# Norm statistics with tokens on partitions, two u units moved into the norm stage, convolution taps from PSUM, and no GpSimd arithmetic in three stages

## Chip, cores and metric

One Trainium2 chip, 8 of its cores. All cores run the same program on their own data (six hold latent tokens, two hold context tokens). The metric is the device time of the slowest core, in microseconds, median of the runs shown.

## What is computed

One layer of a diffusion backbone. The part that the change touches, cut from the reference:

```python
h = _rmsnorm(x, norm1_g) * (1.0 + scale1) + shift1          # scale1, shift1 = silu(c) @ w_ada + b_ada
proj = h @ w_in
q, k, v, u_hy, gates = jnp.split(proj, SPLITS, axis=-1)
# hyena: a short convolution of u_hy over three tokens, then FFT convolutions
u = xp[:, :-2] * w[0] + xp[:, 1:-1] * w[1] + xp[:, 2:] * w[2] + b
...
merged = g_attn * (o_attn @ w_br_attn) + g_hy * (o_hy @ w_br_hy)
x = x + gate1 * (merged @ w_out)
h2 = _rmsnorm(x, norm2_g) * (1.0 + scale2) + shift2
x = x + gate2 * (jnp.square(jax.nn.relu(h2 @ w_up)) @ w_down)
```

## The kernel before

Products are made in about fp32 precision from three fp32r matmuls: every operand is split in an upper part (hi, rounded by a ScalarE copy) and a lower part (lo = value - hi), and `products` (L100 to L104) issues hi*hi, hi*lo and lo*hi. For the 172 tokens that a core owns (174 with the convolution's edges), `products_beside` (L107 to L114) multiplies hi by both parts at once (8 matmuls of 348 or 344 columns, L111) and lo by hi (8 matmuls, L113), and leaves two halves that are added later.

A weight *unit* is a block of 128 x 8 x 128 values (512 KB). It is loaded by SyncE (`weights_load`, L121), copied to hi by ScalarE (`weights_upper`, L133) and made into lo by GpSimd (`weights_lower`, L138). There are RAW = 2 buffers of raw units and SLOTS = 4 of split ones, so the load of unit j waits until the lower part of unit j-2 is made, and ScalarE splits three units ahead (AHEAD = 3).

The program is a row of stages, each with one instruction list per engine and a barrier at its end. A wait is on a semaphore, and each engine works its list in order. The stages:

- norm (`stage_start`, from L143): loads x (8 blocks, 128 features on partitions x 1198 tokens), squares it on ScalarE (L304), sums the squares over features by a matmul with an all-ones matrix (L259; the sum then stands on every partition for 1198 tokens), makes 1/root on that (ScalarE L325, VectorE reciprocal L397), makes scale1 on TensorE (L266, 8 blocks of 8 one-column matmuls) and shift1 on VectorE (L369, dot products of 1024), scales x (L401, three of eight rows on GpSimd at L234), applies scale and shift (L426) and splits the result h into hi (ScalarE L334) and lo (VectorE L418, every third row GpSimd L241). TensorE also makes the two layers of a small filter network (L254). No weight product with h happens here.
- inputs (`stage_inputs`, from L442): 36 units. Eight "u" units (48 matmuls of 512 columns, over all 1024 tokens) stand every fourth or fifth place, between 28 "own" units (q, x2, gates; 16 matmuls, over the core's own tokens). VectorE multiplies a finished u bank by a mask into an SBUF buffer with padding (L655), ScalarE weighs the middle tap (L590), VectorE the left and right tap (L661, L668), GpSimd multiplies the folded result by the mask again (L517), TensorE transposes it (L553), ScalarE moves it (L598) and GpSimd's queue stores it (L522). One `folded` and one `conv` buffer exist. VectorE also adds the halves of the own units (L686) and makes 32 dot products of the modulation (L646), one per unit, whose rows SyncE loads (L492, two buffers) between the unit loads.
- attention, filters, hyena: not touched.
- tail (`stage_tail`, from L1845): 84 units in one row: for 8 outputs an attention product (8 blocks) and a hyena product (4 blocks), then 8 "out", 32 "up" and 8 "down" outputs (the last of 32 blocks, 4 units each). Two units of three get their lower part from GpSimd (L1918), every third from VectorE (`by_dve`, L2037). VectorE adds the halves of each output (L2053), applies gates (L2062 to L2068) or squared ReLU (L2078) and makes the lower part of the next operand (L2085, L2088). The "out" products need all of m_lo, the "down" products u_lo. SLOTS = 10, 7 PSUM banks.

VectorE's list in the tail is, for each end of an output: the adds of that output, the lower part of the previous output, then the weight units that ScalarE was given at the previous end.

## Time and profile before

| | us |
|---|---|
| runs (device time, slowest core) | 1198.04, 1202.57, 1213.32; median 1202.57 |
| profiled execution: its own time | 1198.64 |
| its span, slowest core (5) | 1196.9 |
| norm, 0 to 102.3 | 102.3 |
| inputs, until the first attention matmul at 307.45 | 205 |
| attention, filters, hyena, until about 950 | 643 |
| tail | 247 |

The profile is of the slowest core. The times of its rows count from the first instruction of the span; the span leaves 1.7 us of the execution's own time outside. PE is TensorE's matmul, PEld its weight load, DVE is VectorE, ACT ScalarE, POOL GpSimd, SP SyncE; a "q" behind a name is that engine's queue. L and a number is a line of the kernel. Names read out<-in.

### The profile page before, as it was taken

The page shows a single profiled execution, that of the slowest core. Times are in us where ns is not written, and L with a number is a line of the kernel's source. Part 1 is how long each engine was busy: PE and PEld are TensorE (multiplying, and loading weights), DVE is VectorE, ACT ScalarE, POOL GpSimd, SP SyncE. Part 2 cuts the span into 40 slices and gives each one's busy share as a digit, 9 for nine tenths or more (in the row PEclk, how much of TensorE's full clock was granted, in tenths as well). Part 3 has the DMA queues.
Part 4 walks back from the last instruction along what each step waited for, and adds up shares of the span by engine and source line. Part 5 has one row for each costly group of instructions (what it writes and reads, how often), then busy time and mean ns, then how long its engine had stood idle before and what let it go on. Part 6 is the DMA issues. An engine that isn't in the chain of part 4 may idle for free. (4 is left out here: it accounts for less than half of the span.)

```text
span 1196.9 us, 14600 instructions; the slowest of 8 cores (1175.9 to 1196.9 us)
## 1 busy us (share of the span) xinstructions
PE 983.0 (82%) x5550; PEld 860.7 (72%) x5550; DVE 747.3 (62%) x976; ACT 392.0 (33%) x638; POOL 415.6 (35%) x248
## 2 busy tenths in 40 slices
PE   6805997896799999999984577599989784699796
PEld 2704886796688888888773455388867784699796
DVE  4595778776155456464446663475676497699852
ACT  4322332444123233242221233311111254555550
POOL 0074676776100000000003544033123275477880
PEclk9756999798799999999756778788978886899899
DMA  8723666675522112211302249788658485466650
GB/s 257 212 71 116 211 206 205 216 242 176 182 54 71 46 58 62 79 41 36 123 1 79 88 153 288 245 247 247 194 157 287 171 281 161 128 199 207 213 193 24
DMA packets 58972, 186.29 MB, mean 156 GB/s; under 512 B 8342, under 2 KB 14456, under 8 KB 58264
## 3 DMA queue, kind: packets, MB, share of 16 engines
q1 hardware_dynamic: 47656, 143.56, 38.4%
q0 software_dynamic: 11248, 41.80, 11.4%
q8 instruction: 45, 0.74, 0.3%
q14 instruction: 23, 0.19, 0.0%
HBM read 162.25 MB, written 18.19 MB: 151 GB/s over the span
## 5 line engine op out<-in xcount | busy, mean ns | idle before, releaser
L1918 POOL TENSOR_TENSOR tl_wlo<-hy_raw,tl_whi 128x1024 fp32r<-128x1024 f32 x56 | 151.6, 2730 | 81.3 <-ACT tl_whi L1985 81.2
L140 POOL TENSOR_TENSOR sequence_wlo<-sequence_raw,sequence_whi 128x1024 fp32r<-128x1024 f32 x39 | 105.5, 2712 | 109.3 <-ACT sequence_whi L135 108.3
L1366 POOL DMA_DIRECT2D fi_tab<-in_filt_tab x18 | 10.0, 569 | 354.0 <-POOLq L94 331.2
L135 ACT ACTIVATE sequence_whi<-sequence_raw 128x1024 fp32r<-128x1024 f32 x52 | 54.7, 1058 | 147.8 <-DMA sequence_raw<-in_w_inputs 125.2
L1113 DVE TENSOR_REDUCE at_nmax<-at_s 86x1 f32<-86x1280 f32 x32 | 46.3, 1482 | 77.2 <-PE at_s L978 77.2
L1985 ACT ACTIVATE tl_whi<-hy_raw 128x1024 fp32r<-128x1024 f32 x84 | 87.4, 1051 | 15.6 <-PE tl_b L113 14.4
L102 PE MATMUL ip_u<-sequence_hhi,sequence_whi 128*128 128x512 f32 x128 | 54.7, 427 | 39.8 <-PEq L94 39.8
L1619 POOL DMA_DIRECT2D hy_tab<-in_hy_tab x48 | 25.9, 541 | 141.1 <-PE hy_b L104 115.8
L646 DVE SCALAR_TENSOR_TENSOR ip_prod<-ip_wa,all_silu 128x1024 f32<-128x1024 f32 x32 | 68.1, 2129 | 2.0 <-DMA ip_wa<-in_w_adaT 2.0
L102 PE MATMUL at_proj<-sequence_whi,sequence_hhi 128*128 128x256 f32 x224 | 65.5, 292 | 4.0 <-DVE at_v L1147 4.0
L1057 ACT ACTIVATE at_e<-at_s,at_nmax 86x1280 f32<-86x1280 f32 x32 | 42.3, 1322 | 72.1 <-DVE at_nmax L1113 72.1
L104 PE MATMUL at_proj<-sequence_whi,sequence_hlo 128*128 128x256 f32 x224 | 63.3, 283 | 0.0
L103 PE MATMUL at_proj<-sequence_wlo,sequence_hhi 128*128 128x256 f32 x224 | 63.3, 283 | 0.0
L102 PEld LDWEIGHTS ip_u<-sequence_hhi,sequence_whi 128*128 128x128 f32 x128 | 26.8, 210 | 45.1 <-issue 39.8
L102 PE MATMUL fi_b<-fi_xhi,fi_tab 128*128 128x512 f32 x68 | 31.6, 465 | 30.1 <-POOL fi_xlo L1377 14.7
L111 PE MATMUL ip_o<-own_x,sequence_whi 128*128 128x348 f32 x224 | 44.2, 342 | 13.8 <-DVE ip_gates L686 6.1
L111 PE MATMUL tl_b<-tl_uop,tl_whi 128*128 128x344 f32 x256 | 47.9, 330 | 8.3 <-DVE tl_uop L2088 8.3
L111 PE MATMUL tl_b<-tl_hop,tl_whi 128*128 128x344 f32 x256 | 47.7, 330 | 7.8 <-DVE tl_hop L2092 7.8
L103 PE MATMUL ip_u<-sequence_hlo,sequence_whi 128*128 128x512 f32 x128 | 53.8, 420 | 0.0
L104 PE MATMUL ip_u<-sequence_hhi,sequence_wlo 128*128 128x512 f32 x128 | 53.7, 420 | 0.0
L2053 DVE TENSOR_TENSOR tl_other<-tl_b,tl_other 128x172 f32<-128x172 f32 x64 | 21.2, 331 | 49.1 <-ACT tl_other L1992 48.9
L1377 POOL TENSOR_TENSOR fi_xlo<-fi_eo,fi_xhi 128x512 fp32r<-128x512 f32 x34 | 43.6, 1315 | 20.8 <-ACT fi_xhi L1443 20.8
(284 smaller groups left out, 2833.6 us busy)
## 6 DMA issues: line engine op xcount, KB each, us to landing
hy_raw<-in_w_tail SPq DMA_DIRECT2D x84, 512.0 KB, 4.7
hy_tab<-in_hy_tab POOLq DMA_DIRECT2D x48, 512.0 KB, 4.8
sequence_raw<-in_w_inputs SPq DMA_DIRECT2D x36, 512.0 KB, 4.9
ip_wa<-in_w_adaT SPq DMA_DIRECT2D x32, 512.0 KB, 5.5
sequence_raw<-in_w_kv SPq DMA_DIRECT2D x16, 512.0 KB, 4.2
fi_tab<-in_filt_tab POOLq DMA_DIRECT2D x16, 512.0 KB, 7.2
s_spec<-fi_ob SPq DMA_DIRECT2D x28, 256.0 KB, 2.2
hy_spec<-s_spec SPq DMA_DIRECT2D x14, 512.0 KB, 5.0
```

The costliest lines, as they stand in the source:

```text
L102: pe.matmul(out, w_hi, x_hi, start=first, stop=False)
L103: pe.matmul(out, w_hi, x_lo, start=False, stop=False)
L104: return pe.matmul(out, w_lo, x_hi, start=False, stop=last)
L111: pe.matmul(out[:, 0:2], w, x[k], start=first and k == 0, stop=False)
L135: act.activation(g.w_hi[:, j % SLOTS], g.raw[j % RAW][:], ACT.Copy).then_inc(g.hi_done, 1)
L140: pool.tensor_tensor(g.w_lo[:, j % SLOTS], g.raw[j % RAW][:], g.w_hi[:, j % SLOTS], ALU.subtract).then_inc(g.lo_done, 1)
L646: dve.scalar_tensor_tensor(out=prod[:], in0=wa[n % AB][:], scalar=1.0, in1=g.silu[:], op0=ALU.mult, op1=ALU.mult, accum_out=g.mod[:, at:at ...
L1057: act.activation(out[0:QT], scores[m][0:QT, 0:KEYS], ACT.Exp, bias=nmax[0:QT, m:m + 1], accum_out=total[0:QT, u % 2:u % 2 + 1]).then_inc(e ...
L1113: dve.tensor_reduce(nmax[0:QT, m:m + 1], scores[m][0:QT, 0:KEYS], AX.X, ALU.max, negate=True).then_inc(maxed[m], 1)
L1377: pool.tensor_tensor(x_lo[:, x], src, x_hi[:, x], ALU.subtract).then_inc(split_lo, 1)
L1918: pool.tensor_tensor(w_lo[j % SLOTS][:], raw[j % RAW][:], w_hi[j % SLOTS][:], ALU.subtract).then_inc(lo_done, 1)
L1985: act.activation(w_hi[j % SLOTS][:], raw[j % RAW][:], ACT.Copy).then_inc(hi_done, 1)
```

## The change

- Norm: the sums of squares are made with the squared block as the stationary operand and one column of ones, so that tokens stand on partitions (10 tiles of up to 128 tokens, one column each). Variance, root and reciprocal are then on 128 x 10 values; ten matmuls (`rows`) spread the result over the partitions again, and ScalarE copies it out. The sixteen 512 KB blocks for scale1 and shift1 have a place each, laid over h, so that SyncE loads them without waits. Scale and 1/root are applied in one instruction (`norm`), the shift in ScalarE's hi and VectorE's lo instruction. After four scale blocks TensorE goes on with row k of the first two u units as soon as h_lo(k) is there (`first_units`), with the other four scale blocks between.
- Inputs: starts with unit 2; four own units stand between u units. The taps read the u banks in PSUM, with weights that are zeroed for tokens past 256 on context cores (`cw_in`); mask, padding and the GpSimd multiply are gone; `conv` and `folded` are doubled; three buffers for the dot products, which are dealt out by `MODS`.
- Norm, inputs and tail: GpSimd computes no lower part or product any more (two memsets and the identity stay), VectorE does all of it; GpSimd's queue issues DMAs only.

```diff
+        scale_rows = [0, KD, 1, KD + 1, 4, 5, 6]
+        ws = [st.over(f"ws{n}", h_at + scale_rows[n] * row, [P, KD, P]) for n in range(KD - 1)]
+        ws.append(st.over("ws7", g.w_hi_at + (SLOTS - 1) * row, [P, KD, P]))
+        shift_rows = [2, KD + 2, 3, KD + 3]
+        wa = [st.over(f"wa{n}", h_at + shift_rows[n] * row, [P, D]) for n in range(HALF)]
+        wa += [st.sb(f"wa{n}", [P, D]) for n in range(HALF, KD)]
...
-            for j in range(RAW):
-                weights_lower(pool, g, j)
-            pool.wait_ge(rstd, len(CHUNKS))
-            for k in POOL_ROWS:
-                pool.tensor_tensor(x[k][:], x[k][:], r[:], ALU.mult).then_inc(normed_pool, 1)
-            pool.wait_ge(f_out, 16)
-            n = 0
-            for k in range(KD):
-                if by_pool(k):
-                    pool.wait_ge(h_h, k + 1)
-                    for hi, lo, cols in parts(k):
-                        ins = pool.tensor_tensor(lo, x[k][:, cols], hi, ALU.subtract)
-                    ins.then_inc(h_l_pool, 1)
-                    n += 1
-            pool.wait_ge(h_l_pool, n)
+            pool.wait_ge(net_h, 2 * len(NET))
+            pool.dma_start(g.net, f[:]).then_inc(f_out, 16)
...
             def token_sum(k):
+
                 pe.wait_ge(squared, k + 1)
-                for i, (at, m) in enumerate(CHUNKS):
-                    mm = pe.matmul(sum_bank[i][:, 0:m], g.ones[:], sq[k % 2][:, at:at + m], start=k == 0, stop=k == KD - 1)
+                for t, (at, m) in enumerate(TILES):
+                    mm = pe.matmul(sum_bank[0:m, t * KD + k:t * KD + k + 1], sq[k % 2][:, at:at + m], g.ones[:, 0:1],
+                                   start=True, stop=True)
...
+            def rows():
+
+                pe.wait_ge(rstd, 1)
+                for t, (at, m) in enumerate(TILES):
+                    mm = pe.matmul(row_bank[:, at:at + m], rt[0:m, t:t + 1].to_broadcast([m, P]), g.ident[0:m, 0:m],
+                                   start=True, stop=True)
+                    if t % 4 == 3 or t == len(TILES) - 1:
+                        mm.then_inc(rows_mm, 1)
+
+            def first_units(k):
+                pe.wait_ge(h_l, k + 1)
+                for n in range(2):
+                    for c in range(2):
+                        at = slice(512 * c, 512 * (c + 1))
+                        products(pe, g.u_bank[n][:, at], g.w_hi[:, n, k], g.w_lo[:, n, k], h_hi[:, k, at], h_lo[:, k, at],
+                                 k == 0, k == KD - 1)
...
+            pe.wait_ge(var, 1)
+            pe.wait_ge(done, 2)
+            rows()
+            for n in range(HALF):
                 scale_unit(n)
+            pe.wait_ge(rows_out, 3)
+            pe.wait_ge(net_pre, 2 * len(NET))
+            pe.wait_ge(g.lo_done, 2)
+            first_units(0)
+            for n in range(HALF, KD - 2):
+                scale_unit(n)
+            first_units(1)
+            for n in range(KD - 2, KD):
+                scale_unit(n)
+            for k in range(2, KD):
+                first_units(k)
...
+            def upper_h(k):
+                act.wait_ge(scaled, k + 1)
+                act.wait_ge(shifted, k + 1)
+                for hi, _, cols in parts(k):
+                    ins = act.activation(hi, x[k][:, cols], ACT.Identity, bias=g.mod[:, SHIFT1 + k:SHIFT1 + k + 1])
+                ins.then_inc(h_h, 1)
...
             act.wait_ge(fb_done, 1)
             for i in range(2):
                 pre(0, i)
-            act.wait_ge(cond_in, 48)
-            act.activation(prod, g.silu[:], ACT.Sigmoid).then_inc(sig, 1)
-            act.activation(silu[:], cond[:], ACT.Sigmoid).then_inc(sig, 1)
             square(0)
+            for i in range(2):
+                sine(0, i)
             square(1)
             for i in range(2):
-                sine(0, i)
-            for i in range(2):
                 pre(1, i)
-            for k in range(2, KD):
+            for k in range(2, 5):
                 square(k)
-            act.wait_ge(done, 3)
-            act.activation(lam_x[:], lam_s[:], ACT.Exp).then_inc(lam_e, 1)
             for i in range(2):
                 sine(1, i)
+            for k in range(5, KD):
+                square(k)
+            act.wait_ge(cond_in, 32)
+            act.activation(silu[:], cond[:], ACT.Sigmoid).then_inc(sig, 1)
+            act.wait_ge(rows_in, 16)
+            act.activation(prod, g.silu[:], ACT.Sigmoid).then_inc(sig, 1)
             act.wait_ge(var, 1)
-            act.activation(r[:], r[:], ACT.Sqrt).then_inc(std, 1)
+            act.activation(rt[:], rt[:], ACT.Sqrt).then_inc(std, 1)
+            for i, (at, m) in enumerate(ROW_BANKS):
+                act.wait_ge(rows_mm, i + 1)
+                act.activation(r[:, at:at + m], row_bank[:, at:at + m], ACT.Copy).then_inc(rows_out, 1)
             for j in range(RAW):
...
+            def scales(half):
+                dve.wait_ge(scale_mm, (half + 1) * HALF)
+                at = slice(half * HALF, (half + 1) * HALF)
+                bank = row_bank if half else sum_bank
+                dve.wait_ge(above_done, 1)
+                step(dve.tensor_tensor(g.a1[:, at], bank[:, MOD_AT:MOD_AT + HALF], above[:, at], ALU.add))
+                dve.tensor_tensor(g.a1[:, at], g.a1[:, at], g.n1[:, at], ALU.mult).then_inc(scale_done, 1)
+                dve.wait_ge(scale_done, half + 1)
+
+            def norm(k):
+                dve.scalar_tensor_tensor(out=x[k][:], in0=x[k][:], scalar=g.a1[:, k:k + 1], in1=r[:], op0=ALU.mult,
+                                         op1=ALU.mult).then_inc(scaled, 1)
+
+            def lower_h(k):
+                dve.wait_ge(h_h, k + 1)
+                for hi, lo, cols in parts(k):
+                    ins = dve.scalar_tensor_tensor(out=lo, in0=x[k][:, cols], scalar=g.mod[:, SHIFT1 + k:SHIFT1 + k + 1],
+                                                   in1=hi, op0=ALU.add, op1=ALU.subtract)
+                ins.then_inc(h_l, 1)
...
+            dve.wait_ge(summed, KD)
+            last = TILES[-1][1]
+            full = len(TILES) - 1
+            dve.tensor_reduce(rt[:, 0:full], sum_bank[:, 0:full * KD].rearrange("p (t k) -> p t k", k=KD), AX.X, ALU.add)
+            step(dve.tensor_reduce(rt[0:last, full:], sum_bank[0:last, full * KD:MOD_AT], AX.X, ALU.add))
+            dve.tensor_scalar(rt[:], rt[:], 1.0 / D, EPS, ALU.mult, ALU.add).then_inc(var, 1)
+            dve.wait_ge(std, 1)
+            dve.reciprocal(rt[:], rt[:]).then_inc(rstd, 1)
+            dve.wait_ge(sig, 2)
             step(dve.tensor_tensor(g.silu[:], g.silu[:], prod, ALU.mult))
-            for n in range(KD // 2):
-                modulation(n)
-            dve.wait_ge(summed, KD)
-            for i, (at, m) in enumerate(CHUNKS):
-                ins = dve.tensor_scalar(r[:, at:at + m], sum_bank[i][:, 0:m], 1.0 / D, EPS, ALU.mult, ALU.add)
-            ins.then_inc(var, 1)
-            for n in range(KD // 2, KD):
-                modulation(n)
-                if n - KD // 2 < len(CHUNKS):
-                    at, m = CHUNKS[n - KD // 2]
-                    dve.wait_ge(std, 1)
-                    dve.reciprocal(r[:, at:at + m], r[:, at:at + m]).then_inc(rstd, 1)
-            dve.wait_ge(rstd, len(CHUNKS))
-            for k in range(KD):
-                if k not in POOL_ROWS:
-                    dve.tensor_tensor(x[k][:], x[k][:], r[:], ALU.mult).then_inc(normed, 1)
+            dve.wait_ge(rows_out, 3)
+            scales(0)
+            norm(0)
+            norm(1)
+            weights_lower(dve, g, 0)
+            norm(2)
+            shift(0)
+            weights_lower(dve, g, 1)
+            norm(3)
+            shift(1)
+            lower_h(0)
+            shift(2)
+            lower_h(1)
+            scales(1)
+            dve.wait_ge(f_out, 16)
+            for k in range(2, KD):
+                if k + 2 < KD:
+                    norm(k + 2)
+                if k + 1 < KD:
+                    shift(k + 1)
+                lower_h(k)
+            weights_lower(dve, g, RAW)
...
-    for n in range(U_ALL):
+    own, out = iter(OWN_UNITS), [("u", n) for n in range(IN_START)]
+    for n in range(IN_START, U_ALL):
+        out += [next(own) for _ in range(4)]
         out.append(("u", n))
-        out += [next(own) for _ in range(3 + n % 2)]
-    return out
+    return out + list(own)
...
+    MODS = {}
+    left = REST
+    for j in range(IN_START, N):
+        some = min(left, 2 if UNITS[j][0] == "u" else 0 if UNITS[j - 1][0] == "u" else 1)
+        MODS[j] = range(REST - left, REST - left + some)
+        left -= some
+    MODS[N - 1] = range(MODS[N - 1].start, REST)
...
+                if n >= 2:
+                    act.wait_ge(conv_done, n - 1)
+                u = g.u_bank[n % 2]
+                for w, cols in ((cw, slice(0, CTX)), (cw_in, slice(CTX, L))):
+                    ins = act.activation(conv[n % 2][:, cols], u[:, cols], ACT.Identity, scale=w[:, n, 1:2],
+                                         bias=w[:, n, 3:4])
+                ins.then_inc(middle, 1)
...
+            for j in range(IN_START, N + 2):
+                last, at = UNITS[j - 1] if j <= N else (None, None)
+                if last == "u" and at >= IN_START:
+                    if j < N:
+                        upper(j + AHEAD)
...
-            def evacuate_u(n):
-                dve.wait_ge(unit_mm, U_AT[n] + 1)
+            def weigh(n):
+
+                u, c, to = g.u_bank[n % 2], conv[n % 2], folded[n % 2]
+                half = L // 2
+                dve.wait_ge(middle, n + 1)
+                for w, a, b in ((cw, 1, CTX), (cw_in, CTX, L)):
+                    ins = dve.scalar_tensor_tensor(out=c[:, a:b], in0=u[:, a - 1:b - 1], scalar=w[:, n, 0:1], in1=c[:, a:b],
+                                                   op0=ALU.mult, op1=ALU.add)
+                ins.then_inc(left_done, 1)
+                dve.wait_ge(left_done, n + 1)
...
+                dve.tensor_copy(to[:, half:half + 1], c[:, L - 1:L])
+                dve.scalar_tensor_tensor(out=to[:, L - 1:half:-1], in0=u[:, half + 1:L], scalar=cw_in[:, n, 2:3],
+                                         in1=c[:, half:L - 1], op0=ALU.mult, op1=ALU.add).then_inc(conv_done, 1)
...
+            for j in range(IN_START, N + 2):
+                last, at = UNITS[j - 1] if j <= N else (None, None)
+                if last and last != "u":
+                    add_parts(j - 1)
+                if j < N:
+                    weights_lower(dve, g, j + AHEAD)
+                if last == "u" and at >= IN_START:
+                    weigh(at)
+                if j - 2 >= IN_START and UNITS[j - 2][0] == "x2":
                     own_weigh(UNITS[j - 2][1])
-                for x in ada:
+                for x in MODS.get(j, ()):
...
-            for j in range(N):
-                if not by_dve(j):
-                    pool.wait_ge(hi_done, j + 1)
-                    pool.tensor_tensor(w_lo[j % SLOTS][:], raw[j % RAW][:], w_hi[j % SLOTS][:], ALU.subtract
-                                       ).then_inc(lo_done, 1)
...
-                if by_dve(j):
-                    lower(j)
+                lower(j)
...
-                waiting = [j for j in split_after[b] if by_dve(j)]
+                waiting = split_after[b]
```

## Rows read from the trace of the kernel before

**Rows 1.** Cores: span and mean granted TensorE clock
```profile
core 5: 1196.9 us, clock 0.855
```

**Rows 2.** Busy time by stage: stretch, length, engines with instructions, clock, DMA, GB/s
```profile
102.30:300.00 197.70, 173.85 (x895) 154.56 (x896) 143.81 (x168) 68.35 (x109) 129.87 (x55) 0.88 0.65 209
...
1035.00:1186.00 151.00, 142.38 (x1033) 142.11 (x1034) 108.82 (x129) 74.20 (x132) 100.92 (x37) 0.97 0.54 168
```

**Rows 3.** Timeline of VectorE, up: start, length, instruction
```profile
1071.99 0.32 DVE L2053 TENSOR_TENSOR tl_other<-tl_b,tl_other 128x172 f32<-128x172 f32 x1
...
1072.85 0.33 DVE L2053 TENSOR_TENSOR tl_other<-tl_b,tl_other 128x172 f32<-128x172 f32 x1
...
1073.72 1.22 DVE L2037 TENSOR_TENSOR tl_wlo<-hy_raw,tl_whi 128x1024 fp32r<-128x1024 f32 x1
1074.86 0.33 DVE L2053 TENSOR_TENSOR tl_other<-tl_b,tl_other 128x172 f32<-128x172 f32 x1
1075.22 2.17 DVE L2078 SCALAR_TENSOR_TENSOR tl_u<-tl_other 128x172 f32<-128x172 f32 x1
1077.31 2.53 DVE L2088 TENSOR_TENSOR tl_uop<-tl_u,tl_uop 128x172 fp32r<-128x172 f32 x1
1079.77 0.32 DVE L2053 TENSOR_TENSOR tl_other<-tl_b,tl_other 128x172 f32<-128x172 f32 x1
```

**Rows 4.** Timeline of TensorE in the tail
```profile
1003.18 2.63 PE L111 MATMUL tl_b<-tl_mop,tl_whi 128*128 128x344 f32 x8 [19.40 <-DVE tl_mop L2085]
...
1069.20 1.45 PE L111 MATMUL tl_b<-tl_hop,tl_whi 128*128 128x344 f32 x8
...
1071.36 1.45 PE L111 MATMUL tl_b<-tl_hop,tl_whi 128*128 128x344 f32 x8
...
1120.98 2.63 PE L111 MATMUL tl_b<-tl_uop,tl_whi 128*128 128x344 f32 x8 [8.30 <-DVE tl_uop L2088]
```

**Rows 5.** Timeline of VectorE in the tail, before up
```profile
957.44 0.34 DVE L2053 TENSOR_TENSOR tl_other<-tl_b,tl_other 128x172 f32<-128x172 f32 x1 [1.43 <-ACT tl_other L1992]
...
969.95 0.33 DVE L2053 TENSOR_TENSOR tl_other<-tl_b,tl_other 128x172 f32<-128x172 f32 x1
...
971.81 1.22 DVE L2037 TENSOR_TENSOR tl_wlo<-hy_raw,tl_whi 128x1024 fp32r<-128x1024 f32 x1
...
1025.03 1.49 DVE L2072 SCALAR_TENSOR_TENSOR tl_x<-tl_other,all_mod,tl_x 128x172 f32<-128x172 f32 x1
```

**Rows 6.** Busy time, two stretches of norm (columns as Rows 2)
```profile
31.50:45.00 13.50, 13.49 (x85) 10.54 (x83) 3.56 (x7) 7.62 (x8) 0.00 (x0) 1.00 0.59 199
45.00:64.00 19.00, 14.29 (x64) 13.95 (x64) 16.06 (x18) 2.35 (x3) 0.34 (x1) 0.51 0.90 268
```

**Rows 7.** Timeline of TensorE in norm
```profile
43.15 1.84 PE L266 MATMUL no_mod<-no_silu,no_ws 128*128 128x1 f32 x16
45.60 3.57 PE L266 MATMUL no_mod<-no_silu,no_ws 128*128 128x1 f32 x16 [0.61 <-DMA no_ws<-in_w_scale]
```

**Rows 8.** Timeline of TensorE in inputs: own units between two u units
```profile
116.04 1.60 PE L111 MATMUL ip_o<-own_x,sequence_whi 128*128 128x348 f32 x8
...
123.46 0.42 PE L102 MATMUL ip_u<-sequence_hhi,sequence_whi 128*128 128x512 f32 x1
```

**Rows 9.** Timeline of VectorE: the second u unit is done
```profile
135.50 1.29 DVE L655 TENSOR_TENSOR ip_pad<-ip_u,ip_mask 128x512 f32<-128x512 f32 x2 [4.02 <-PE ip_u L104]
```

**Rows 10.** Groups by line, inputs: busy us, mean ns, idle before
```profile
L140 POOL TENSOR_TENSOR sequence_wlo<-sequence_raw,sequence_whi 128x1024 fp32r<-128x1024 f32 x37 | 98.9, 2682 | 47.1 <-ACT sequence_whi L135 46.2 <-POOLq L94 0.8
L646 DVE SCALAR_TENSOR_TENSOR ip_prod<-ip_wa,all_silu 128x1024 f32<-128x1024 f32 x32 | 68.1, 2129 | 2.0 <-DMA ip_wa<-in_w_adaT 2.0
```

**Rows 11.** DMA issues: KB each, median us from issue to landing
```profile
sequence_raw<-in_w_inputs SPq DMA_DIRECT2D x36, 512.0 KB, 4.9
```

**Rows 12.** Timeline, end of inputs and start of attention
```profile
298.02 0.33 SPq L509 DMA_DIRECT2D s_gates<-ip_gates  x1
...
307.45 0.77 PE L102 MATMUL at_s<-sequence_hhi,sequence_whi 128*128 128x512 f32 x1 [6.88 <-PEq L94]
```

More of the change, by code:

```diff
@@ L423, in _ @@
-            for k in range(KD):
-                if k in POOL_ROWS:
-                    dve.wait_ge(normed_pool, k - POOL_ROWS[0] + 1)
-                dve.tensor_scalar(x[k][:], x[k][:], g.a1[:, k:k + 1], g.mod[:, SHIFT1 + k:SHIFT1 + k + 1], ALU.mult, ALU.add
-                                  ).then_inc(h_done, 1)
-                if k >= 2 and not by_pool(k - 2):
-                    lower(k - 2)
-            for k in (KD - 2, KD - 1):
-                if not by_pool(k):
-                    lower(k)
```

357 lines of the change are left out of this document (154 added, 203 removed).

## The prediction, made before the result was known

> **What bounds the kernel now.** First the cores: core 5 ends last [rows 1]. The sum is made on it and against the profiled execution's own 1198.64 us (span 1196.9 and 1.7 around it); the median of the runs, 1202.57, is 3.9 above. Then the busy time by stage: the change touches norm, inputs and tail, some 554 us; the 643 between are taken as unchanged. Norm is the first 102.3 us, and no product with h is in it. In inputs TensorE has 174 of 198 us, in up and down 142 of 151 [rows 2]. So TensorE is the floor of inputs and of the tail, and what can be won there is its idle time.
>
> The timeline of VectorE tells where that comes from. With GpSimd computing, an add or product of 172 elements takes 2.17 and 2.53 us (1075.22, 1077.31); the add behind them, at 1079.77, 0.32 [rows 3]. VectorE waits for GpSimd's instruction. That is what TensorE waits for: 19.4 us ahead of the "out" products, 8.3 in "down", each followed by eight matmuls at 2.63 us where 1.28 is usual (the next group starts 2.16 after the last) [rows 4].
>
> **Tail.** Removed: 56 lower parts on GpSimd. Added: 56 on VectorE. One there takes 1.14 us start to start (1073.72 to 1074.86), and the add, the squared ReLU and the lower part of an "up" output take 0.86 without GpSimd (1071.99 to 1072.85) [rows 3]. So VectorE needs 1.14 + 0.86 = 2.00 us per unit, and TensorE 2.16 [rows 4]. Before, three units took 7.78 us (1071.99 to 1079.77), 2.59 each: VectorE fell behind by the banks' depth and "down" waited. After, it keeps up by 0.16 per unit; the 8.3 us and the 1.35 of slow start go: -9.7. Cover lost: if each unit cost VectorE 0.3 more, "up" would again be VectorE's, at 2.30, and 4.5 us come back.
>
> Attention and hyena products: 16 outputs, in 8 pairs. A pair costs VectorE 1.86 without GpSimd (969.95 to 971.81) [rows 5], in all 14.9. By the order of the list, 17 lower parts (units 4 to 20) stand ahead of the last m_lo: 17 x 1.14 = 19.4. Together 34.3 from the first gather at 957.44 [rows 5]: 991.7, plus 0.6 of waits, 992.3. "Out" started at 1003.18 [rows 4], so -10.9. TensorE's 12 units (25.9) hide under it. The last "out" product's update (L2072) takes what the same kind takes uncontended, 0.4, and not 1.49 us [rows 5], on the path into the second norm: -1.1. Tail: -21.7, bounds -5 (waits in VectorE's list take back 0.3 per unit in "up" and 12 us ahead of "out") and -27 ("out" follows on TensorE's work at once but for 5 us).
>
> **Norm.** Work for TensorE changes shape. Sums of squares were 8 x 6 wide instructions; now 8 x 10 one-column matmuls with a 128-column load each. The nearest row is the scale block: 8 such matmuls in 3.57 us at the low clock, 1.84 at the high [rows 7]. Which holds: from 31.5 to 45, wide sums between them, the granted clock is 1.00 (2.4 GHz); from 45 to 64, with nothing but one-column matmuls, 0.51 (1.2 GHz) [rows 6]. Nearly everything up to 87 us is of that kind now, so I take the low one: a block's sum is 10/8 x 3.57 = 4.46. The first can start when its square is made, about 11.2; eight take 35.7, the second network layer and its hand-over some 6: 53 us. Variance, root, reciprocal on ten columns: 2; `rows`, ten small matmuls, and the last copy: 5, so 60 (before, 1/root was done at 60.2). But four scale blocks stand behind `rows`: 4 x 3.57 = 14.3, so scale1 is there at 74.
>
> From there VectorE: four norms at 1.35 (1.22 per 1024 elements, scaled to 1198), two lower parts 2.3, two shifts 3.0, to the first h_lo at 86.5; a second shift and h_lo, 89.5. Then it waits in `scales(1)` for the last four scale blocks, which TensorE makes between rows 0 and 1 of the first units: 5 + 5 (at mixed clock) + 4 + 5 from 86.5: about 105. What is left for VectorE: 4 norms 5.4, 5 shifts 7.1, 6 h_lo 9.0, 21.5 in sum, so 127; the last row's 12 matmuls, a lower part and the barrier: norm ends at 131.5 instead of 102.3. That is +29, with two u units done. Bounds: 122 (high clock all through) and 140 (low all through).
>
> DMA hides: 16 blocks and 8 rows of x and two units, 14.5 MB, at the 268 GB/s of 45 to 64 [rows 6] are in by 55 to 60.
>
> **Inputs.** Left: 6 u and 28 own units. A u unit took 12.0 us (123.46 to 135.50) [rows 8, 9]; at the slightly higher clock of other stretches 10.9; I take 11.7. Three own units took 7.42 (116.04 to 123.46) [rows 8], 2.47 each; 2.16 in the tail [rows 4]; 2.35 taken. Transposes 1.4. A period of u and four own is 11.7 + 9.4 + 1.4 = 22.5. Supply within it: a unit's way is 4.9 us of landing [rows 11], 0.5, a copy 1.06 and the lower part, which falls from 2.68 on GpSimd [rows 10] to 1.14; two are under way, so 3.8 to 4.6 per unit with waits in line. While a u unit runs, three split and two raw ones gather, and the four own units behind it live on these. So the period is TensorE's. At the start that store is missing: units 4, 5 and 6 come at the supply's pace and the taps of u 0 and 1 stand ahead on ScalarE and VectorE; about 32 until the first u unit is done. Then five periods, 112.5, and the last four own units with one transpose 10.8: 155.3. From the last own unit to attention 7: the gates' store, issued at 298.02, stood 9.4 ahead of 307.45 [rows 12], and u 7 is now turned two units earlier. Attention starts at 131.5 + 155.3 + 7 = 293.8, before at 307.45: -13.6.
>
> VectorE's load: 36 lower parts 41, 32 dots 41 (1.3 each uncontended; their mean was 2.13 beside GpSimd [rows 10]), taps 8 x 3.0, own adds and q 27: 133 of 155. Reading taps from PSUM isn't shown for these lines; bounds per u unit 2.6 (as from SBUF) and 4.0, 11 us over all, hidden while VectorE has 20 us to spare, and on the path if not. The removed mask multiply of VectorE (1.29 for a pair [rows 9]) gives back what the split of the taps at token 256 adds.
>
> Sum: 1198.64 - 13.6 - 21.7 = 1163.3. Forecast 1163; its own range 1150 to 1178.
>
> **Rivals.**
>
> A, the high clock in norm. For: 2.4 GHz was held from 31.5 to 45 with half the work one-column [rows 6]. Against: the next stretch. It gives 8 x 2.3 for the sums, then limited by ScalarE's squares (-12), 1.84 per early scale block (-7), and -4 later: 1140.
>
> The Trainium skill's page "TensorE: Matmul & The Clock Gate" (Part 1, What's actually happening) says that the throttled state is the default and activity releases it. Back-to-back one-column matmuls are activity, and by that reading rival A is what comes; the granted 0.51 of 45 to 64 us speaks against it for this shape.
>
> B, the pace per unit stays. Inputs took 197.7 us for 36 units [rows 2], 5.5 each, paced by the loads in their longer part. If landings grow (67 blocks of 512 KB in less time, and norm's pause gone), 34 units at 5.5 are 187, attention starts at 325.5: +18, total 1195. For: two raw buffers only, DMA busy 0.65 already [rows 2]. Against: 1.5 us less in each round.
>
> C, VectorE becomes the bound, the slower side. Its list is strictly in order, and a lower part that waits for a load holds up the adds, taps and dots behind it. If it keeps the 54 us that it idled in inputs (197.7 less 143.8, rows 2) on top of 133 of work, attention starts at 131.5 + 187 + 7 = 325.5, +18; and the tail stays at its bound, -5. Total 1198.6 + 18 - 5 = 1212, slower than before. It decides from where VectorE is over nine tenths busy in inputs while TensorE waits for lower parts.
>
> **Numbers.** Forecast 0.50, A 0.12, B 0.20, C 0.13, something not listed 0.05. A 2% difference, about what a measurement can tell here, is 24 us: faster is below 1178.5. The forecast gives nearly all of its half, A all, B a little: 0.65. Slower (above 1226.6) only in C's far end: 0.05. Within 2%: 0.30. The range for eight in ten, 1138 to 1200, leaves out C and some of either end.
>
> **What would show it.** Norm ends at 125 to 138, VectorE idle 12 to 18 us ahead of the second `scales`, one-column matmuls at 0.22 us an instruction and granted clock near 0.5 until the first u row. Attention's first matmul at 285 to 305. No VectorE instruction of 172 columns over 0.5 us in the tail; "out" starts some 40 us after the tail's first matmul, not 50; no wait in "down". Wrong if norm ends past 140, if the u period is over 25 us, if TensorE's wait ahead of "out" stays near 19, or if VectorE is fully busy in inputs.

## The result and the profile after

The changed kernel takes 1214.8 us (median of 20 runs, beside 1198.4 for the kernel before, 20 runs too): ratio 1.0133, 95% interval 1.0111 to 1.0155. It is slower, by less than 2%. The forecast was 1163, the range 1138 to 1200. The profiled execution took 1213.18 us, and its slowest core is core 5 again.

Windows of core 5 in the kernel after: stretch, its length, busy us of TensorE, its weight loads, VectorE, ScalarE and GpSimd, granted clock, DMA share, GB/s.

```profile
31.00:45.00 14.00, 14.00 (x69) 13.91 (x69) 0.00 (x0) 6.11 (x7) 0.70 (x1) 1.00 1.00 323
...
124.00:342.00 218.00, 158.23 (x803) 143.94 (x801) 122.20 (x210) 70.57 (x118) 8.86 (x12) 0.82 0.58 194
```

Inputs lasts 218 us, and TensorE stands still in 60 of them. VectorE is busy in 122, 56%, so it isn't the bound. DMA carries 194 GB/s where the stretch of norm above it shows 323, so it isn't the bound either. With room on every engine and on the DMA, what is left to suspect is the order of work, and the waits say which. First those of TensorE, ScalarE and VectorE between 124 and 342 (line waited at, releaser: us in total, times, longest), then SyncE's own, from 120 to 345:

```profile
ACT sequence_whi L135 <- DMA sequence_raw<-in_w_inputs: 121.8, 26, 10.8
DVE sequence_wlo L140 <- ACT sequence_whi L135: 80.7, 21, 10.4
...
PE ip_o L111 <- DVE ip_gates L740: 24.3, 4, 10.7
```

```profile
SPq L556 <- DVE ip_prod L706: 146.8, 29, 11.4
...
SPq L130 <- DVE sequence_wlo L140: 25.3, 10, 6.7
```

ScalarE waits for raw blocks of weights, which would point at the DMA. The second view points elsewhere: SyncE, which issues those loads, spends 146.8 us at another load, the one of a modulation block (L556). It waits there for the VectorE dot (L706) that frees the block's buffer, and the unit loads stand behind it. In the kernel before the same wait is there, smaller:

```profile
SPq L130 <- POOL sequence_wlo L140: 97.0, 31, 5.2
SPq L492 <- DVE ip_prod L646: 57.2, 24, 7.1
```

One turn of it in the kernel after, timeline of SyncE, then of the other engines around it:

```profile
300.37 0.44 SPq L130 DMA_DIRECT2D sequence_raw<-in_w_inputs  x1
302.52 7.30 SPq L556 DMA_DIRECT2D ip_wa<-in_w_adaT  x2
309.86 0.96 SPq L130 DMA_DIRECT2D sequence_raw<-in_w_inputs  x2
```

```profile
306.00 1.06 ACT L135 ACTIVATE sequence_whi<-sequence_raw 128x1024 fp32r<-128x1024 f32 x1 [5.49 <-DMA sequence_raw<-in_w_inputs]
...
307.10 1.23 DVE L140 TENSOR_TENSOR sequence_wlo<-sequence_raw,sequence_whi 128x1024 fp32r<-128x1024 f32 x1 [4.35 <-ACT sequence_whi L135]
...
308.24 1.22 DVE L706 SCALAR_TENSOR_TENSOR ip_prod<-ip_wa,all_silu 128x1024 f32<-128x1024 f32 x1
```

A unit load is issued at 300.37. The next things in SyncE's list are two modulation loads, each of which needs a dot. The dot for the second is queued in VectorE's list behind the lower part (307.10) of the very unit just being loaded. So the load lands (306.0), is split, the dot runs, and only then, at 309.86, goes the next unit load. For 9.5 us (300.37 to 309.86) SyncE issued no further unit load, though the second raw buffer came free with the lower part that VectorE made from 300.13 to 301.36. All this lay under a u unit of 12 us (302.6 to 314.6), the time in which the store for the four own units should fill. The Trainium skill, "DMA: Bandwidth & Descriptors", section "Anatomy of one DMA — SWDGE (gpsimd) path", says that DMA engines don't wait on semaphores, and that any such wait happens on the issuing sequencer ahead of dispatch. The rows agree for SyncE: its two modulation loads, with the wait between them, fill 7.30 us, and the unit load comes right behind.

The tail is as forecast. TensorE's timeline, the start of the "out" products and of "down", and VectorE's in "up":

```profile
1029.26 2.63 PE L111 MATMUL tl_b<-tl_mop,tl_whi 128*128 128x344 f32 x8 [11.44 <-DVE tl_mop L2127]
```

```profile
1129.62 1.02 PE L113 MATMUL tl_b<-tl_hop,tl_wlo 128*128 128x172 f32 x8
1130.48 1.45 PE L111 MATMUL tl_b<-tl_uop,tl_whi 128*128 128x344 f32 x8
```

```profile
1088.83 1.22 DVE L2079 TENSOR_TENSOR tl_wlo<-hy_raw,tl_whi 128x1024 fp32r<-128x1024 f32 x1
1090.11 0.34 DVE L2095 TENSOR_TENSOR tl_other<-tl_b,tl_other 128x172 f32<-128x172 f32 x1
1090.48 0.34 DVE L2120 SCALAR_TENSOR_TENSOR tl_u<-tl_other 128x172 f32<-128x172 f32 x1
1090.74 0.33 DVE L2130 TENSOR_TENSOR tl_uop<-tl_u,tl_uop 128x172 fp32r<-128x172 f32 x1
1090.98 1.22 DVE L2079 TENSOR_TENSOR tl_wlo<-hy_raw,tl_whi 128x1024 fp32r<-128x1024 f32 x1
```

"Down" follows on "up" without a gap, as before; what is gone is the wait of 8.30 us three groups into "down", and the slow group behind it [rows 4]. A unit of "up" costs VectorE 2.15 us (1088.83 to 1090.98), with the squared ReLU (L2120) at 0.34 where 2.17 stood and the lower part of its output (L2130) at 0.33 where 2.53 stood [rows 3]. "Out" starts 40.3 us after the tail's first matmul at 988.97; before it was 50.4 (952.75 to 1003.18).

### The profile page after: what moved, and what is told of

Same layout as the page of the kernel before. It is cut to its first block and busy times, and to the rows that moved or that the text cites. A ratio compares the mean times of both kernels' runs of the same rounds, so it can differ in the third digit from the quotient of the medians.

```text
span 1211.4 us, 14847 instructions; the slowest of 8 cores (1195.5 to 1211.4 us)
## 1 busy us (share of the span) xinstructions
PE 1008.0 (83%) x5682; PEld 894.2 (74%) x5682; DVE 687.8 (57%) x1087; ACT 395.3 (33%) x648; POOL 110.9 (9%) x137
## 3 DMA queue, kind: packets, MB, share of 16 engines
q0 software_dynamic: 11392, 42.32, 11.1%
## 5 line engine op out<-in xcount | busy, mean ns | idle before, releaser
L140 DVE TENSOR_TENSOR sequence_wlo<-sequence_raw,sequence_whi 128x1024 fp32r<-128x1024 f32 x52 | 63.3, 1222 | 97.7 <-ACT sequence_whi L135 97.7
L2079 DVE TENSOR_TENSOR tl_wlo<-hy_raw,tl_whi 128x1024 fp32r<-128x1024 f32 x84 | 101.2, 1220 | 7.2 <-ACT tl_whi L2027 7.2
L135 ACT ACTIVATE sequence_whi<-sequence_raw 128x1024 fp32r<-128x1024 f32 x52 | 54.6, 1057 | 141.2 <-DMA sequence_raw<-in_w_inputs 121.8
L111 PEld LDWEIGHTS ip_o<-own_x,sequence_whi 128*128 128x128 f32 x224 | 44.9, 236 | 50.3 <-issue 38.2
L102 PE MATMUL own_u<-sequence_hhi,sequence_whi 128*128 128x512 f32 x128 | 55.4, 433 | 19.3 <-DVE own_x L432 19.3
L103 PE MATMUL own_u<-sequence_hlo,sequence_whi 128*128 128x512 f32 x128 | 54.0, 422 | 0.0
L104 PE MATMUL own_u<-sequence_hhi,sequence_wlo 128*128 128x512 f32 x128 | 53.9, 421 | 0.0
L1049 PE MATMUL at_turn<-at_diag,at_e 86*128 86x86 f32 x320 | 47.1, 302 | 3.2 <-ACT at_aT L1120 2.8
L1049 PEld LDWEIGHTS at_turn<-at_diag,at_e 86*128 86x128 f32 x320 | 45.3, 217 | 5.9 <-ACT at_aT L1120 3.6
L1059 PE MATMUL at_turn<-at_aT,at_v 128*128 128x86 f32 x320 | 45.9, 308 | 2.5 <-ACT at_aT L1120 2.5
L1059 PEld LDWEIGHTS at_turn<-at_aT,at_v 128*128 128x128 f32 x320 | 45.0, 224 | 3.8 <-ACT at_aT L1120 3.3
```

Source lines behind the costliest of these rows:

```text
L102: pe.matmul(out, w_hi, x_hi, start=first, stop=False)
L103: pe.matmul(out, w_hi, x_lo, start=False, stop=False)
L104: return pe.matmul(out, w_lo, x_hi, start=False, stop=last)
L111: pe.matmul(out[:, 0:2], w, x[k], start=first and k == 0, stop=False)
L135: act.activation(g.w_hi[:, j % SLOTS], g.raw[j % RAW][:], ACT.Copy).then_inc(g.hi_done, 1)
L140: pool.tensor_tensor(g.w_lo[:, j % SLOTS], g.raw[j % RAW][:], g.w_hi[:, j % SLOTS], ALU.subtract).then_inc(g.lo_done, 1)
```

## The experiments

All ratios are to the kernel before on the same chip (medians of 1189 to 1200 us there). "Attention" is the time of its first matmul on the profiled core: 307.4 before, 342.2 after. The profiled core isn't the same in every run, and cores differ, so where it matters the text gives all eight: 298.8 to 308.5 before, 335.3 to 344.7 after. Theory Q is the ring just read. P is a pace set by the two raw buffers and the landing, V is VectorE's work.

**Late modulation loads.** SyncE's list only:

```diff
-                at = j - RAW
-                while loaded < REST and (at >= N or loaded < min(REST, MODS[at].stop + 1)):
+                at = j - RAW - 1
+                while loaded < REST and at >= IN_START and (at >= N or loaded < MODS[at].stop):
```

> The kernel after, with only SyncE's list in inputs changed: the load of a modulation block stands three unit loads behind instead of two, and none is fetched ahead of its step. Same loads, same dots, same order on every other engine. Theory Q (one in-order queue): the profile after has SyncE 146.8 us at the modulation load, waiting for the dot that frees its buffer, and the dot stands behind the lower part of a unit whose load was just issued, so one unit load is under way where two could be. If that is it, SyncE's wait for the dots falls below 20 us, attention's first matmul comes at 298 to 312 instead of 342.2, and the total is 30 to 44 us below the kernel after (1170 to 1185). Rival P (two raw buffers, landing and two conversions set a pace per unit, whatever the order): the wait only moves to the unit load, attention at 335 or later, total within 6 us of after. Rival V (VectorE's work): no change either, and VectorE over 80% busy in inputs.

Ratio 0.9939 (0.9912 to 0.9966), against 1.0133: two lines of order are worth 1.9%, some 23 us. The wait at the modulation loads fell from 146.8 to 2.7 us, and attention starts at 315.6, 26.6 earlier. The eight cores have it at 306.4 to 317.2: four lie inside Q's window of 298 to 312, four up to 5 us behind it. Core 5, the one read in the kernel after, has 308.5 instead of 342.2, though on another chip. A period (from one u unit to the next) is 24.8 us with one of 29.4 on the profiled core 2, and TensorE is busy in 23.9 of a short one; in the kernel after, on core 5, periods were 27.5 to 34.1. So Q holds, and P and V fall. The gain in total, 23 us, is less than the 30 to 44 that Q expected.

```profile
SPq L130 <- DVE sequence_wlo L140: 143.8, 34, 10.9
```

SyncE still waits 144 us, but now for the raw buffer itself, which is the wait that ought to be there.

**The tail alone**, in the kernel before:

> The kernel before with the tail alone of the change: all 84 lower parts of the tail's weights on VectorE. Norm and inputs as before. The forecast's tail term was -21.7 (bounds -5 and -27), and the profile after has the stretch from attention on 20.3 us shorter. If the tail's part stands by itself, 1174 to 1182. Rival: part of the 20.3 came from the higher clock and the pause ahead of attention in the kernel after; then 1184 to 1192.

Ratio 0.9835 (0.9813 to 0.9856), 1169.3 us beside 1189.4: 20 us, the 20.3 of the kernel after. The tail's part stands by itself, and the rival falls.

**Late modulation loads, and the lower parts of inputs back on GpSimd.** The edit holds more than the expectation says: SyncE's list isn't the one of the kernel after, it has the late order of the first experiment. Besides that, the lower parts move from VectorE's list to GpSimd's (cut to the main line):

```diff
             for j in range(IN_START, N):
+                weights_lower(pool, g, j + AHEAD)
                 if j in TURN:
```

> The kernel after, with the lower parts of inputs' units (from the fourth on) computed on GpSimd again; SyncE's list as in after. Dots, adds and taps on VectorE then no longer stand behind a lower part that waits for a load. Theory Q: SyncE's wait at the modulation loads falls from 146.8 to under 80 us though nothing of its list changed, and the kernel is not slower than after in spite of GpSimd's 2.1 to 2.7 us per lower part and VectorE's slower dots beside it: 1190 to 1212. Rival P: a slower lower part lengthens the round, 1220 or more. Note: the lower part's place on GpSimd stands ahead of the store of a turned u.

Ratio 0.9990 (0.9969 to 1.0011), attention at 319.6 (313.7 to 321.4 on the eight cores). The run can't test what it was meant for. SyncE's wait at the modulation loads is 8.9 us, but the late order alone has it at 2.7. So it is to be read beside the late loads (0.9939, up to 0.9966, same chip): with that order, the lower parts on GpSimd make the kernel some 6 us slower. GpSimd took 2461 ns for a lower part and VectorE 1815 for a dot beside it, against 1223 and 1220 in the kernel after. Whether GpSimd's lower parts alone would have opened the ring, no run shows.

**No modulation at all in inputs.** The 32 loads and dots are left out, and the vectors that they make (scale, shift and gates behind norm) set to a constant; a first form, with these vectors left unset, gave no result:

> The kernel after without the 32 modulation loads of inputs (16 MB) and without their 32 dots on VectorE (39 us); the shift, gate and scale vectors behind norm are set to 0.5. The run with late loads brought 1.9% of the kernel before (ratio 1.0133 to 0.9939), attention at 315.6 instead of 342.2, and a period of 24.8 us that TensorE fills. If the order of SyncE's list was all, this run adds only what the dots and the traffic still cost where TensorE waits: ratio 0.975 to 0.992, attention 304 to 315, periods still 24 to 25. If traffic or VectorE's load were a limit beside it, periods fall below 24 and the ratio below 0.97.

Ratio 0.9870 (0.9801 to 0.9939), attention at 311.3, periods 24.8 to 26.8. Sixteen megabytes and 39 us of VectorE less bring attention only 4.3 us earlier than the reordering did (3.6 in the mean of the eight cores). Traffic and VectorE's load weren't what held the units.

**The start of inputs mended**, on top of the late loads: fifth unit's load ahead of the constants, fourth unit's split ahead of the wait for them:

> The kernel with late modulation loads, and the start of inputs mended: the load of the fifth unit is issued at the end of norm, ahead of the four small constants, and the lower and upper part of the fourth unit stand ahead of the wait for these constants. In the profile with late loads the four own units from 125.9 to 151.9 have 10.7 us of work in 26 us, and the first u unit starts at 154.7. If that is the supply's start-up, as the forecast had it (32 us to the end of the first u unit), the u unit starts at 140 to 148, attention at 302 to 309, ratio 0.982 to 0.989. Rival: the taps of u 0 and 1 (6 us on VectorE, their transposes behind the third and fourth own unit) set it; then the u unit still starts after 150 and the ratio stays within 0.003 of 0.994.

Ratio 0.9929 (0.9903 to 0.9955), within 0.003 of 0.994; the u unit started at 153.5 on the profiled core, 27.2 us behind the first own unit (28.8 with late loads only). The rival held. Attention at 308.7 isn't the edit's: that core ran periods at a higher clock (u units of 11.1 instead of 12.8 us), and the eight cores have it at 303.4 to 324.1, no earlier than the late loads alone.

**Filler matmuls in norm:**

```diff
+            pe.wait_ge(g.hi_done, 1)
+            for _ in range(30):
+                pe.matmul(g.u_bank[0][:, 0:512].rearrange("p (k m) -> p k m", k=4), g.w_hi[:, 0, 0], g.w_hi[:, 0, 0:4], start=True, stop=True)
```

> The kernel with late modulation loads, and 30 matmuls of 512 columns whose output nobody reads, on TensorE between the fourth scale block and the first row of the first units, where TensorE had nothing to do from 68 to 80 us (granted clock 0.50, and 0.68 in the 18.5 us behind it). It tests rival A of the prediction at the place where it can be tested for nothing: if activity holds the clock high, the granted clock of 80 to 98.5 rises above 0.85, the two rows of first units and four scale blocks there take 14 instead of 17.5 us, and attention comes 3 to 4 us earlier. If the clock is not TensorE's bound there or does not follow the filler, no change (within 0.002 of the run with late loads).

Windows with late loads only, then with the filler:

```profile
68.00:80.00 12.00, 0.22 (x2) 0.13 (x1) 11.44 (x15) 2.02 (x3) 0.00 (x0) 0.50 0.25 87
80.00:98.50 18.50, 17.49 (x87) 15.54 (x88) 3.68 (x7) 2.42 (x4) 0.00 (x0) 0.68 0.01 1
```

```profile
68.00:80.00 12.00, 10.41 (x35) 8.15 (x34) 10.75 (x15) 1.48 (x2) 0.00 (x0) 0.74 0.23 69
80.00:98.50 18.50, 16.79 (x84) 14.71 (x84) 4.37 (x8) 2.96 (x4) 0.00 (x0) 0.71 0.03 14
```

The clock followed the filler while it ran (0.50 to 0.74), and not into the stretch behind (0.68 to 0.71). The last product of norm ended at 125.6, with or without (125.5). Ratio 0.9971 (0.9932 to 1.0011): nothing gained in total. Attention lay at 302.0 to 309.8 on the eight cores, a little ahead of the late loads' 306.4 to 317.2; with one execution of each on two chips, that isn't put down to the filler.

**Kernel before, lower parts of inputs on VectorE**, one edit:

```diff
+            for j in range(RAW, AHEAD):
+                weights_lower(dve, g, j)
             for j, (kind, n) in enumerate(UNITS):
+                weights_lower(dve, g, j + AHEAD)
                 if kind == "u":
```

> The kernel before, with one edit: in inputs the lower parts are made by VectorE, at the head of each step of its list, and GpSimd keeps the masks and stores. SyncE's list is the one of before (one modulation load behind each unit load, two buffers): each of those loads needs a dot that stands behind a lower part which the next unit load needs as well, so nothing is held up by it. Theory Q (it is the pair of both orders, not the lower part's place on VectorE, that costs): not slower than before, 0.985 to 1.000, with SyncE's wait at the modulation loads under 80 us. Rival C' (lower parts in VectorE's in-order list hold up the adds, and through two banks TensorE, by themselves): slower than before, 1.008 or more.

Ratio 0.9882 (0.9862 to 0.9901), attention at 295.6. The lower part's place on VectorE is a gain of 14 us under the old list of SyncE. A dot costs 1214 ns instead of 2129 [rows 10]. SyncE waits 66.5 us at the modulation loads, more than the 57.2 before, and the kernel is faster all the same: the length of that wait isn't the harm by itself.

**The same kernel with the ring closed.** In SyncE's list:

```diff
                 weights_load(sp, g, j)
+                if j == AHEAD:
+                    load_ada(next(ada))
+                    load_ada(next(ada))
```

> The kernel before with the lower parts of inputs on VectorE (ratio 0.9882), with one edit: SyncE issues the modulation loads two steps further ahead of the unit loads. Each now needs the dot of a step that begins with the lower part of the unit whose load was just issued, the ring that theory Q blames in the kernel after. Nothing else is added. Q: SyncE's wait at the modulation loads rises from 66 us to over 120, attention comes at 312 or later instead of 295.6, ratio 1.002 or more. Rival P or V: loads further ahead do no harm, ratio within 0.004 of 0.988.

Ratio 1.1187 (1.1118 to 1.1256), 1335.8 us, attention at 453.4. The mechanism is as forecast and its size far beyond: 158 us for two loads issued earlier.

```profile
SPq L492 <- DVE ip_prod L646: 283.5, 30, 14.6
```

```profile
208.08 0.43 SPq L130 DMA_DIRECT2D sequence_raw<-in_w_inputs  x1
212.59 1.06 ACT L135 ACTIVATE sequence_whi<-sequence_raw 128x1024 fp32r<-128x1024 f32 x1 [8.51 <-DMA sequence_raw<-in_w_inputs]
...
213.68 1.22 DVE L140 TENSOR_TENSOR sequence_wlo<-sequence_raw,sequence_whi 128x1024 fp32r<-128x1024 f32 x1 [6.00 <-ACT sequence_whi L135]
...
215.07 1.22 DVE L646 SCALAR_TENSOR_TENSOR ip_prod<-ip_wa,all_silu 128x1024 f32<-128x1024 f32 x1
...
217.08 0.33 SPq L130 DMA_DIRECT2D sequence_raw<-in_w_inputs  x1
```

Load, split, lower part, dot, next load: 9.0 us for each unit, with one load under way at a time (208.08 to 217.08). This is the kernel after's ring, in a kernel that has nothing else of the change but the lower parts.

**Both gains together:** the kernel before with lower parts on VectorE in inputs and tail.

> The kernel before with the two parts of the change that each brought time by themselves: lower parts on VectorE in inputs (0.9882 alone) and in the tail (0.9835 alone). Norm, its statistics, the order of units and the taps from SBUF are those of before. If the two add up, as stages one behind the other should, 0.9882 + 0.9835 - 1 = 0.972, 1158 to 1162 on a chip where before takes 1192. If the tail only gave back what inputs had cost (clock, transfers running ahead), 0.980 or more.

Ratio 0.9667 (0.9618 to 0.9715), 1155.0 us. It beats both kernels, and the parts add up: 0.972 was expected, the interval ends at 0.9715. Attention at 295.2.

**Another order of units**, on the mended start:

> The kernel with late modulation loads and the mended start, with the own units dealt out in another order behind the two u units of norm: 1, 5, 5, 5, 4, 4 ahead of the six u units and 4 at the end, instead of 4 each. In the mended start four own units stand with 11 us of work between 126 and 153.5, since no u unit runs behind which raw units could gather. If that missing store is the price of the two u units in norm, the first u unit of inputs starts at 138 to 142 (it needs the taps of u 0, done at 137.7), attention comes 7 to 12 us earlier (297 to 302) and the ratio is 0.983 to 0.988. Rival: periods of five own units run short of raw units and give the gain back: ratio within 0.003 of 0.993.

Ratio 0.9889 (0.9828 to 0.9950): undecided. Attention came at 319.9 (306.0 on the earliest core), not at 297 to 302. The profile shows why: the u unit began at 142.8, just behind the forecast 138 to 142, after 10.4 us of waiting for the taps of u 0, but a later period of five own units stood 8.1 us at once.

**Taps of u 1 later**, fifth unit split ahead of the constants:

> The kernel with late modulation loads and the mended start, with one more change of order at the start of inputs: upper and lower part of the fifth unit stand ahead of the wait for the four constants, and the taps of u 1 (3 us on VectorE) stand behind the lower part of the sixth unit instead of ahead of it. In the mended start the lower part of the sixth unit was made at 140.6, though its raw block had been split by ScalarE at 135.8 and the load of the eighth waits for it; the u unit started at 153.5. If the taps in VectorE's list set that start, the u unit starts at 140 to 147, attention comes 5 to 10 us earlier, ratio 0.984 to 0.989. Rival (the landing of each load behind the lower part two before it sets it): the u unit after 150, ratio within 0.003 of 0.993.

Ratio 0.9887 (0.9826 to 0.9948), too wide to tell from 0.9929. The u unit started at 152.8, but norm ended later on this core, so the stretch from the first own unit is 23.1 us and no longer 27.2: the taps, or the earlier split of the fifth unit, were a part of it. Attention came at 314.6 (300.7 on the earliest core). What was left had another name. TensorE's wait between 128 and 156:

```profile
PE ip_o L111 <- DVE ip_q L740: 9.2, 1, 9.2
```

**First adds ahead too:**

> The kernel of the last run (late modulation loads, mended start, taps of u 1 behind the sixth lower part), with the copies and adds of the first two own units moved ahead of the wait for the constants. In the last run's profile TensorE stood 9.2 us ahead of the fifth unit (134.9 to 144.1) though that unit was split at 133.2: the wait is for VectorE's add of the first own unit, which frees one of the two own banks and stands in VectorE's list behind the sixth lower part and the taps. If that is what set the start, the fifth unit runs by 135 to 138, the wait on the add disappears, the sixth waits for its own lower part (139.5 there), and the u unit starts at 145 to 148 instead of 152.8; attention 4 to 8 us earlier, ratio 0.981 to 0.987. Rival (the pace of the loads sets it): the wait only changes its name, u unit after 151, ratio within 0.003 of 0.989.

Ratio 0.9862 (0.9842 to 0.9883), and by the intervals faster than the mended start (from 0.9903). The wait on the add is gone and the first three own units run at once (126.5 to 133.4), but the u unit starts at 151.2, 24.7 behind the first of them, and not at 145 to 148. So the ratio fell inside the expected 0.981 to 0.987 without the step that was to bring it there. TensorE now waits in the transposes, between 126 and 152:

```profile
137.12 1.97 PE L601 MATMUL ip_t<-all_ident,ip_folded 128*128 128x128 f32 x8 [3.70 <-DVE ip_folded L727]
...
149.61 1.94 PE L601 MATMUL ip_t<-all_ident,ip_folded 128*128 128x128 f32 x8 [7.98 <-ACT ip_turned L648]
```

ScalarE's copy that empties the transposes' banks (L648) stands in its list behind an upper part (L135) that had waited 4.2 us for a load:

```profile
147.92 1.06 ACT L135 ACTIVATE sequence_whi<-sequence_raw 128x1024 fp32r<-128x1024 f32 x1 [4.18 <-DMA sequence_raw<-in_w_inputs]
148.88 1.07 ACT L648 ACTIVATE ip_turned<-ip_t 128x512 f32<-128x512 f32 x2
```

It is the same pattern again, on ScalarE: something ready stands behind something that waits for a load.

## Why the prediction was wrong

On the profiled core the forecast put attention at 293.8; it came at 342.2. Behind it the kernel was to be 21.7 us shorter and is 20.3 shorter. So 48.4 us of the miss lie ahead of attention and 1.4 behind it (1163.3 + 48.4 + 1.4 = 1213.1, measured 1213.18). By the prediction's steps:

| step | forecast | measured | off |
|---|---|---|---|
| norm ends | 131.5 | 125.0 | -6.5 |
| to the end of the first u unit in inputs | 32 | 40.5 | +8.5 |
| five periods | 112.5 | 149.1 | +36.6 |
| last four own units | 10.8 | 17.7 | +6.9 |
| to attention | 7 | 9.9 | +2.9 |

**Norm.** The shape was right: token sums of 4.25 us a block (forecast 4.46), VectorE idle 15.25 us ahead of the second `scales` (12 to 18), that one at 98.5 (105). But the price of a sum was met by luck: it was taken from the low clock, and the granted clock was 1.00 while the sums ran. The scale blocks came at 2.7 us and not 3.57; four of them are 3.4 of the 6 us by which the first `scales` was early (68.0, forecast 74):

```profile
25.94 25.11 PE L260 MATMUL no_sums<-all_ones,no_sq 128*128 128x1 f32 x120 [1.97 <-ACT no_sq L335]
...
56.87 10.93 PE L268 MATMUL no_sums<-no_silu,no_ws 128*128 128x1 f32 x64
```

**The step that failed** is the supply in inputs: "three split and two raw ones gather, and the four own units behind it live on these. So the period is TensorE's." It priced one unit's way (landing, copy, lower part) and counted two under way. It never followed what stands in SyncE's list between two unit loads, nor that the change moves the dots behind lower parts in VectorE's list and the modulation loads one step ahead in SyncE's. A row that pointed to it is in the profile before: 57.2 us at L492, 24 times. Of the periods' 36.6 us, 28.1 went with the order of the loads (149.1 to 121.0, both on core 5, on two chips). 8.5 are left. TensorE's work itself was priced well: with late loads that core is busy in 22.2 us of a short period's 23.8, where 22.5 stood in the sum. What the sum lacked is a wait for VectorE's add, 1.6 us in four periods and 4.9 in one. In the last own units the ring costs the same way: 17.7 against 12.8 with late loads on the same core.

**The start of inputs** was sized at 32 us from the supply alone. It took 40.5, and in three attempts a wait moved from one in-order list to the next (add behind lower part, taps, copy behind upper part) and the stretch from the first own unit to the u unit went from 28.8 us to 27.2, 23.1 and 24.7. These are single executions on different cores. What the shortest start would be wasn't found.

**The tail** held: "out" 10.1 earlier (forecast 10.9), "down" 9.9 shorter (9.7), and from its first matmul to the end 21.7 (244.1 to 222.4), the forecast to the tenth. One price in it was off: VectorE's unit of "up" is 2.15 us and not 2.00, so it keeps up with TensorE's 2.15 with nothing to spare. The stages between, taken as unchanged, grew by 1.5.

**The rivals.** A, the high clock: it was granted, 1.00, from 31 to 45, but the sum blocks took 4.25 us all the same and A's gain didn't come. The Trainium skill, "TensorE: Matmul & The Clock Gate" (Part 1, What's actually happening), says that activity releases the throttle; the granted 1.00 agrees. The duration of the blocks doesn't follow from it. B and C both put attention at 325.5, still 17 early; B's cause, a pace that the loads and buffers set, fell with the late loads. C's total, 1212, comes within 3 us of the measured 1214.8, and that is luck: it has +18 ahead of attention (measured +34.8) and only -5 in the tail (measured -21.7), and the two errors cancel. Half its mechanism is right: a lower part that waits for a load holds up what is behind it in VectorE's list. But its test, VectorE over nine tenths busy, was wrong: the list blocked at 56%. And lower parts in VectorE's list aren't enough, since the kernel before with that edit gained 14 us. What C lacked was the way back from the dots to SyncE.

**What is left open.** With the ring opened and the start mended the changed kernel stands at 0.9862, and the old one with two of its edits at 0.9667. Averaged over the eight cores, late loads (1170.7 us of span) and the best kernel (1148.2) are 22.4 us apart, and 19.9 of these lie ahead of attention. On core 0, norm is 21.9 us longer with late loads (125.8, and 103.9) and inputs only 10.5 shorter (180.8, and 191.3), though two u units of 11.1 us have moved. So, as an estimate from these rows, the move would come out about even at best, with no wait in inputs. A part of what is missing stands in the four own units behind norm: on the profiled core 2 TensorE is idle in 12.3 us of 28.7 there, at a granted clock of 0.66, while the best kernel's first 26.1 us of inputs have no idle time, at 0.94. The rest wasn't separated. Whether statistics with tokens on partitions pay by themselves wasn't tried.

## What to carry to other kernels

When work moves into an engine's in-order list, follow each semaphore from that list to the queues that issue loads, and back: if a load waits for an instruction that stands behind the use of the load just issued, one load is under way however many buffers there are, and no engine need be busy for it. Read the DMA queue's own waits as early as the engines' busy time: 57 us on a transfer that nobody needs soon were a reason to ask. The length alone doesn't answer, as 66.5 us stood there in a faster kernel; ask what the freeing instruction stands behind. And take a change that bundles several edits apart: two of these were worth 3.3%, and their partners took it all back.

## What was unexpected of the hardware

- The sum blocks took 209 ns a recorded instruction (25.11 us for 120) under a granted clock of 1.00, and TensorE's weight loads were busy in nearly all of it (25.02). Before, a scale block of the same form took 115 at the same clock (1.84 for 16, [rows 6, 7]). So this price didn't follow the granted clock. Why, no run here tells.
- GpSimd beside VectorE: dots at 1220 ns without it, 1815 with its lower parts and late loads, 2129 before. With one GpSimd mask of 3.3 us per u unit left, in the kernel before with lower parts on VectorE, the lower part that began beside such a mask took 3.42 us, not 1.22. The Trainium skill, "Advanced Engine Details and Errata", section "GPSIMD Details", says that the two share a read and a write interface and conflict where a VectorE instruction has two SBUF inputs; the dots and lower parts are such, and these numbers agree.
- Taps read from PSUM, in the kernel after: 2.95 us for a u unit on VectorE (134.23 to 137.18), within the bounds of 2.6 and 4.0.
